# Attention stage: each low half of a weight made in two operations of 128x512 instead of one of 128x1024

## The chip, the cores and the metric

The kernel runs on the 8 cores of one Trainium2 chip. Every core computes 256 of the 2048 output rows on its own; nothing is exchanged between the cores. The time is that of the slowest core, in device microseconds (us).

## The reference, cut to what matters

One layer with three causal mixers on the same modulated, normalised input `h`; the stage that changes computes mixer A, the gates, the merge and the output:

```python
# per head, strictly causal, block by block
z = q @ k.T * scale
a = exp(log_sigmoid(z) + log_surv)      # log_surv: log of the product of (1 - sigmoid(z)) of later keys
o_a = a @ v
y_a = o_a * silu(z_a)
merged = (sigmoid(g_a) * (y_a @ w_branch[0]) + sigmoid(g_b) * (y_b @ w_branch[1])
          + sigmoid(g_c) * (y_c @ w_branch[2]))
y = merged @ w_out
out = standardize(alpha * x + (1 + gate) * y) * ln_g + ln_b
```

All is float32. The gates `g_a`, `g_b`, `g_c` are products of `h` with columns of `w_in`.

## The kernel before

Every product with a weight is made of three TensorE passes over values split into a rounded high part and a low part that holds the rest (`three_passes`). The weights come in units of 128x2048, each in two pieces of 128x1024 (512 KB). A piece goes this way: a DMA puts it into `w_raw`; ScalarE writes its high part (`w_hi`, L70, `split_high`); VectorE or GpSimd writes raw minus high (`w_lo`, L76, `split_low`). Piece 0 is VectorE's, piece 1 is GpSimd's. `w_raw` has one buffer for each piece, `w_hi` and `w_lo` have two for each (even and odd units), so the next load of a piece waits until the low half of the unit before is made (`after(sp, w_lo_done[piece], ...)` in `load_piece`, L1530).

The last stage, `attention_and_output`, weaves two kinds of work. The attention of 8 heads is cut into 64 parts of 128 queries by up to 512 keys. Slot n of the program holds, by engine:

- TensorE: scores of part n (`c_z`, L1580, L1586), some 3.25 steps of the weight products (`c_acc`, L84), the transposes of part n-2 (`c_t`, L1592), and in every second slot the product with the values (`c_o`, L1606) of parts n-4 and n-3, which waits for the low half of part n-3;
- ScalarE: the two sigmoids of part n, the high half of part n-2 (`c_aT_hi`, L1693), then the weights' `w_hi` and the gates' sigmoids that fall to the slot;
- VectorE: the scan of part n (`c_left`, L1774), the low half of part n-2 (`c_aT_lo`, L1781), then the weights' `w_lo`, then the banks it has to take (L1800, L1803);
- GpSimd: a copy of one column (`c_left`, L1902), the multiply of part n (`c_hit`, L1905), then the weights' `w_lo` and additions.

Each engine works through its list in this order; no scheduler moves anything. A unit is 16 steps, about 5 slots. In the slot that holds step `UNIT_START[i] + 2` VectorE makes the low half of piece 0 of unit i+1; at step +6 GpSimd makes that of piece 1; the SyncE queue asks for the pieces of unit i+2 at +3 and +7 and also carries the loads of the heads' keys (L1535) and values (L1540), in one line. `LATE` is 14: from unit 14 on VectorE makes both pieces.

The lines that tie it together:

```python
if s == UNIT_START[i] + 2:
    split(i + 1)                                    # VectorE, before
if s == UNIT_START[i] + 6 and i + 1 < LATE:
    split(i + 1)                                    # GpSimd, before
after(sp, w_lo_done[piece], max(u for u in range(i) if home(u) == home(i)))   # SyncE: load of unit i
pe.wait_ge(lo_done, QBLK * (c + 1))                 # TensorE, ahead of c_o
```

Of the kernel before, what the change touches and what calls it, by code (L numbers as in the profile page):

```python
# [18 lines left out]
F32 = mybir.dt.float32  # L19
F32R = mybir.dt.float32r  # L20
ACT = mybir.ActivationFunctionType
ALU = mybir.AluOpType
# [25 lines left out]
PIECE = UC_ALL // 2  # L48
# [12 lines left out]
def after(eng, sem, value):  # L61

    if value > 0:
        eng.wait_ge(sem, value)
# [8 lines left out]
def split_low(w, place, unit, piece, engine):  # L73

    cols = slice(piece * PIECE, (piece + 1) * PIECE)
    return engine.tensor_tensor(w["lo"][unit % 2][:, cols], w["raw"][place][:], w["hi"][unit % 2][:, cols].bitcast(F32),  # L76
                                ALU.subtract)


def three_passes(nc, out, w_hi, w_lo, h_hi, h_lo, start, stop, weights_first=True):  # L80
# [1273 lines left out]
def keys_of(u):  # L1354

    _, j, b = ATT[u]
    return KC - OWN + (b + 1) * P if j == NKC - 1 else KC
# [21 lines left out]
UNIT_START = [min(s for s in range(NSTEPS) if BANKS[C_STEP[s][0]][0] == i) for i in range(len(C_UNITS))]  # L1379
# [6 lines left out]

STORES = [(0, slice(0, D)), (1, slice(0, D // 2)), (1, slice(D // 2, D))]
LATE = C_UNITS.index(U_BRANCH) - 2
PAIRS = KD // 2
TAIL = 8  # L1390

# [13 lines left out]
def steps_in(n):  # L1405
    return range(steps_until(n - 1) if n else 0, steps_until(n))


def attention_and_output(nc, sem, g, w, par, x, w_all, scr, out):

    with ExitStack() as ctx:
# [35 lines left out]
        w_loaded, w_hi_done, w_lo_done = [s_(f"w_loaded{i}") for i in range(2)], s_("w_hi_done"), [s_(f"w_lo_done{i}") for i in range(2)]  # L1447
# [31 lines left out]
        def home(i):  # L1479

            return 2 if i in PREFETCHED else 1 if i in IN_KEYS else 0

        def raw_of(i):
            return (w, keys_raw, spare_raw)[home(i)]
# [12 lines left out]
        def branch(n):  # L1497

            i, _, pair, _ = BANKS[n]
            return (C_UNITS[i] - U_BRANCH) // 2, pair  # L1500
# [17 lines left out]
        def _(sp):  # L1518
            def load_piece(i, piece):
                if i == PREFETCHED[0]:  # L1520

                    sp.wait_ge(by_dve, sum(BANKS[n][1] != "gate" for n in range(BANK_OF["branch"][-PAIRS])))
                elif i == IN_KEYS[0]:
# [156 lines left out]
        def _(act):  # L1680
# [29 lines left out]
            def take(n):  # L1710
# [9 lines left out]
                elif kind == "branch" and branch(n)[0] == 0:  # L1720
                    pair = branch(n)[1]
                    act.wait_ge(summed, PAIRS + pair + 1)
                    nc.scalar.activation(m_hi[:, 2 * pair:2 * pair + 2, :], total[:, 2 * pair:2 * pair + 2, :], ACT.Copy).then_inc(m_hi_done, 1)
# [27 lines left out]
        def _(dve):  # L1751
# [8 lines left out]
            def scan(u):  # L1760

                width = keys_of(u)
                to, miss = left[u % LEFTS], z_ps[u % 2]
                if u == 0:
                    dve.wait_ge(set_up, 2)
                after(dve, a_done, u - LEFTS + 1)
                after(dve, carried, carries(u - QBLK))
                if ATT[u][1] == NKC - 1:
                    start = 1.0
                else:  # L1770
                    dve.wait_ge(scanned, u - QBLK + 1)
                    start = left[(u - QBLK) % LEFTS][:, 0:1]
                dve.wait_ge(sig_done, u + 1)
                nc.vector.tensor_tensor_scan(to[:, 0:width][:, ::-1], miss[:, 0:width][:, ::-1], hit[u % HITS][:, 0:width][:, ::-1], start,  # L1774
                                             ALU.mult, ALU.bypass).then_inc(scanned, 1)
# [13 lines left out]
            def take(n):  # L1789
                i, kind, arg, _ = BANKS[n]  # L1790
                bank = acc[n % 2]
                if kind == "branch":
# [6 lines left out]
                    if b == 1:  # L1799
                        nc.vector.tensor_tensor(total[:, two, :], bank[:], gate, ALU.mult).then_inc(by_dve, 1)  # L1800
                        return
                    after(dve, summed, count - PAIRS - 1)
                    nc.vector.tensor_tensor(tmp[n % 2][:], bank[:], gate, ALU.mult).then_inc(by_dve, 1)  # L1803
                    if b == 0:

                        dve.wait_ge(by_dve, sum(BANKS[m][1] != "gate" for m in range(n + 1)))
                        dve.wait_ge(summed, PAIRS + pair)
                        nc.vector.tensor_tensor(total[:, two, :], total[:, two, :], tmp[n % 2][:], ALU.add).then_inc(summed, 1)
                        if pair == PAIRS - 1:
                            dve.wait_ge(m_lo_done, pair)  # L1810
# [46 lines left out]
            def split(i):  # L1857
                dve.wait_ge(w_hi_done, 2 * (i - 1) + 1)
                split_low(raw_of(i), 0, i, 0, nc.vector).then_inc(w_lo_done[0], 1)

            def split_second(i):
                dve.wait_ge(w_lo_done[1], i - 1)
                dve.wait_ge(w_hi_done, 2 * (i - 1) + 2)
                split_low(raw_of(i), 1, i, 1, nc.vector).then_inc(w_lo_done[1], 1)

            split(1)
            for n in range(SLOTS):
                if n < NA:
                    scan(n)
                if 0 <= n - LAG < NA:  # L1870
                    low(n - LAG)
                hd, u = divmod(n - PER_HEAD - LAG - 3, PER_HEAD)
                if u == 0 and hd % 2 == 1 and 0 <= hd < HEADS:
                    gated(hd // 2)
                for s in steps_in(n):
                    for i in range(1, len(C_UNITS) - 1):
                        if s == UNIT_START[i] + 2:
                            split(i + 1)
                        if s == UNIT_START[i] + (4 if i + 1 == len(C_UNITS) - 1 else 10) and i + 1 >= LATE:
                            split_second(i + 1)  # L1880
                    bank, r = C_STEP[s]
                    if BANKS[bank][1] == "out" and r % KD == KD - 1:
                        output_rows(bank, r // KD)
                    elif r == 2 * BANKS[bank][3] - 1:
                        take(bank)

        @block.gpsimd
        def _(pool):
            nc.gpsimd.memset(later[:].bitcast(F32), 0.0).then_inc(later_made, 1)
            nc.gpsimd.tensor_copy(ident_r[:], ident[:]).then_inc(later_made, 1)  # L1890
            pool.wait_ge(later_made, 2)

            nc.gpsimd.affine_select(out=later[:], in_=later[:].bitcast(F32), compare_op=ALU.is_gt, fill=FAR, base=0,
                                    pattern=[[-1, P]], channel_multiplier=1).then_inc(later_made, 1)

            def weights(u):
                width, to = keys_of(u), left[u % LEFTS]
                if ATT[u][1] < NKC - 1:
                    pool.wait_ge(scanned, u - QBLK + 1)
                    if u == QBLK:  # L1900
                        pool.wait_ge(set_up, 2)
                    nc.gpsimd.tensor_copy(to[:, KC:KC + 1], left[(u - QBLK) % LEFTS][:, 0:1]).then_inc(carried, 1)  # L1902
                    pool.wait_ge(carried, carries(u))
                pool.wait_ge(scanned, u + 1)
                nc.gpsimd.tensor_tensor(hit[u % HITS][:, 0:width], hit[u % HITS][:, 0:width], to[:, 1:width + 1], ALU.mult).then_inc(a_done, 1)  # L1905

            def split(i):
                pool.wait_ge(w_hi_done, 2 * (i - 1) + 2)
                split_low(raw_of(i), 1, i, 1, nc.gpsimd).then_inc(w_lo_done[1], 1)

            def low_ya(pair):
                pool.wait_ge(ya_hi_done, pair + 1)
                nc.gpsimd.tensor_tensor(ya_lo[:, pair, :], ya[pair % 2][:], ya_hi[:, pair, :].bitcast(F32), ALU.subtract).then_inc(ya_lo_done, 1)

            def take(n):
                if BANKS[n][1] != "branch" or branch(n)[0] == 1:
                    return
                if branch(n)[0] == 0:
                    if branch(n)[1] < PAIRS - 1:
                        low_merged(pool, branch(n)[1])  # L1920
                    return
                b, pair = branch(n)
                two = slice(2 * pair, 2 * pair + 2)
                pool.wait_ge(by_dve, sum(BANKS[m][1] != "gate" for m in range(n + 1)))
                nc.gpsimd.tensor_tensor(total[:, two, :], total[:, two, :], tmp[n % 2][:], ALU.add).then_inc(summed, 1)

            split(1)
            for n in range(SLOTS):
                if n < NA:
                    weights(n)  # L1930
                hd, u = divmod(n - PER_HEAD - LAG - 1, PER_HEAD)
                if u == 3 and hd % 2 == 1 and 0 <= hd < HEADS:
                    low_ya(hd // 2)
                for s in steps_in(n):
                    for i in range(1, len(C_UNITS) - 1):
                        if s == UNIT_START[i] + 6 and i + 1 < LATE:
                            split(i + 1)
                    bank, r = C_STEP[s]
                    if r == 2 * BANKS[bank][3] - 1:
                        take(bank)  # L1940
# [67 lines left out]
```

## Time and profile before

| | |
|---|---|
| median of 3 runs | 814.01 us (806.11 to 828.45) |
| profiled execution | 811.26 us; its slowest core, core 2, has a span of 809.5 us |
| spans of the other cores | 795.8 to 805.1 us |
| TensorE busy on core 2 | 752.1 us, 93% of the span |
| VectorE, ScalarE, GpSimd busy | 445.3, 334.5, 224.5 us |
| attention part of the last stage | from about 572 to 752 us on core 2 |

A span runs from the core's first to its last instruction; the execution's own time is 1.8 us longer than the longest span. All trace times are microseconds from the core's start.

### The profile page before, as it was taken

What the parts mean: (1) busy time and instruction counts of PE and PEld (TensorE: products, weight loads), DVE (VectorE), ACT (ScalarE), POOL (GpSimd) and SP (SyncE); (2) the same over time, 40 slices, a digit from 0 to 9 for tenths busy, and PEclk for the clock granted to TensorE, in tenths of its full rate; (3) what the DMA queues carried; (4) which work ended last, traced back from release to release, by engine and by line L of the source; (5) the groups of instructions that cost most, each with busy time, mean ns of one, the idle gap of its engine ahead of it and who ended that gap; (6) DMA issues with size and microseconds to landing.
All of it is one profiled execution on the core that took longest, in us unless ns stands there. A gap on an engine that the chain in (4) does not pass through costs nothing. (4 is left out here: it accounts for less than half of the span.)

```text
span 809.5 us, 13562 instructions; the slowest of 8 cores (795.8 to 809.5 us)
## 1 busy us (share of the span) xinstructions
PE 752.1 (93%) x5476; PEld 706.1 (87%) x5476; DVE 445.3 (55%) x636; ACT 334.5 (41%) x549; POOL 224.5 (28%) x231
## 2 busy tenths in 40 slices
PE   3779889989999999999999899998899999999986
PEld 2657669989999889998899899998899999999985
DVE  5787454133333340023400299959587887888567
ACT  4455633222112121121211332354477788777431
POOL 0000012200302130011300364401376767696110
PEclk9789999989999999999999999999999999999999
DMA  8994743754423011020110458493567595682481
GB/s 246 325 309 85 131 152 105 208 183 144 169 92 104 2 26 41 1 66 1 22 44 2 159 171 218 141 250 121 144 172 187 143 225 146 191 236 80 157 234 52
DMA packets 52704, 111.01 MB, mean 137 GB/s; under 512 B 4897, under 2 KB 26401, under 8 KB 51618
## 3 DMA queue, kind: packets, MB, share of 16 engines
q1 hardware_dynamic: 38816, 90.22, 39.0%
q10 hardware_dynamic: 13826, 19.93, 8.6%
q8 instruction: 43, 0.70, 0.4%
q14 instruction: 19, 0.16, 0.1%
HBM read 89.16 MB, written 18.87 MB: 133 GB/s over the span
## 5 line engine op out<-in xcount | busy, mean ns | idle before, releaser
L84 PE MATMUL a_acc<-w_hi,a_hp_hi 128*128 128x256 f32 x448 | 130.4, 291 | 4.0 <-DVE a_ev L699 4.0
L84 PE MATMUL a_acc<-w_hi,a_hp_lo 128*128 128x256 f32 x448 | 128.0, 286 | 0.0
L84 PE MATMUL a_acc<-w_lo,a_hp_hi 128*128 128x256 f32 x448 | 127.8, 285 | 0.0
L76 POOL TENSOR_TENSOR w_lo<-w_raw,w_hi 128x1024 fp32r<-128x1024 f32 x25 | 61.3, 2452 | 168.1 <-ACT w_hi L70 168.1
L84 PE MATMUL a_acc<-a_hp_hi,w_hi 128*128 128x512 f32 (+1 forms) x256 | 99.8, 390 | 5.1 <-DVE a_hp_lo L684 5.1
L84 PE MATMUL a_acc<-a_hp_hi,w_lo 128*128 128x512 f32 (+1 forms) x256 | 95.9, 375 | 0.0
L84 PE MATMUL a_acc<-a_hp_lo,w_hi 128*128 128x512 f32 (+1 forms) x256 | 95.8, 374 | 0.0
L84 PEld LDWEIGHTS a_acc<-w_hi,a_hp_hi 128*128 128x128 f32 x448 | 86.2, 192 | 4.2 <-DVE a_ev L699 4.2
L1905 POOL TENSOR_TENSOR c_hit<-c_hit,c_left 128x512 f32<-128x512 f32 (+1 forms) x64 | 75.3, 1178 | 45.4 <-DVE c_left L1774 43.9
L84 PEld LDWEIGHTS a_acc<-w_lo,a_hp_hi 128*128 128x128 f32 x448 | 86.2, 192 | 0.0
L84 PEld LDWEIGHTS a_acc<-w_hi,a_hp_lo 128*128 128x128 f32 x448 | 86.0, 192 | 0.0
L70 ACT ACTIVATE w_hi<-w_raw 128x1024 fp32r<-128x1024 f32 x66 | 67.8, 1054 | 32.3 <-PE b_acc L84 13.9
L84 PE MATMUL b_acc<-ho_hi,w_hi 128*128 128x256 f32 (+1 forms) x256 | 73.8, 288 | 6.6 <-DVE w_lo L76 3.8
L76 DVE TENSOR_TENSOR w_lo<-w_raw,w_hi 128x1024 fp32r<-128x1024 f32 x41 | 62.6, 1536 | 18.2 <-ACT w_hi L70 17.8
L1774 DVE TENSOR_TENSOR_SCAN c_left<-c_z,c_left,c_hit 128x512 f32<-128x512 f32 x48 | 61.4, 1279 | 20.3 <-ACT c_z L1687 15.4
L84 PE MATMUL b_acc<-ho_hi,w_lo 128*128 128x256 f32 (+1 forms) x256 | 72.2, 282 | 0.0
L84 PE MATMUL b_acc<-ho_lo,w_hi 128*128 128x256 f32 (+1 forms) x256 | 72.0, 281 | 0.0
L84 PEld LDWEIGHTS a_acc<-a_hp_hi,w_hi 128*128 128x128 f32 x256 | 49.8, 195 | 13.3 <-DVE a_hp_lo L684 6.0
L84 PE MATMUL c_acc<-ho_hi,w_hi 128*128 128x256 f32 x192 | 55.0, 286 | 2.4 <-PEq L1951 2.4
L84 PEld LDWEIGHTS a_acc<-a_hp_hi,w_lo 128*128 128x128 f32 x256 | 49.4, 193 | 8.9
L84 PEld LDWEIGHTS a_acc<-a_hp_lo,w_hi 128*128 128x128 f32 x256 | 49.7, 194 | 7.3
L804 DVE COPY state<-a_st 128x128 f32<-128x128 f32 x4 | 1.0, 286 | 99.6 <-PE a_st L370 99.6
(262 smaller groups left out, 1889.1 us busy)
## 6 DMA issues: line engine op xcount, KB each, us to landing
w_raw<-in_w_all SPq DMA_DIRECT2D x66, 512.0 KB, 5.5
a_wm<-in_w_mod SPq DMA_DIRECT2D x16, 512.0 KB, 17.6
values<-a_ev ACTq DMA_DIRECT2D x32, 256.0 KB, 2.0
b_raw<-in_w_all SPq DMA_DIRECT2D x16, 512.0 KB, 4.6
a_arena<-in_x SPq DMA_DIRECT2D x12, 512.0 KB, 8.3
keys<-a_ev ACTq DMA_DIRECT2D x24, 256.0 KB, 4.7
a_arena<-in_w_mod SPq DMA_DIRECT2D x8, 512.0 KB, 4.3
k_hl<-keys SPq DMA_DIRECT2D x8, 512.0 KB, 8.0
```

Of the source, the lines that this page charges most:

```text
L70: return nc.scalar.activation(w["hi"][unit % 2][:, cols], w["raw"][place][:], ACT.Copy)
L76: return engine.tensor_tensor(w["lo"][unit % 2][:, cols], w["raw"][place][:], w["hi"][unit % 2][:, cols].bitcast(F32), ALU.subtract)
L84: mm = nc.tensor.matmul(out, a, b, start=start and n == 0, stop=stop and n == 2)
L804: nc.vector.tensor_copy(state[:, 2 * b + hd, :], st_ps[hd][:, 0:P]).then_inc(state_done, 1)
L1774: nc.vector.tensor_tensor_scan(to[:, 0:width][:, ::-1], miss[:, 0:width][:, ::-1], hit[u % HITS][:, 0:width][:, ::-1], start, ALU.mult, AL ...
L1905: nc.gpsimd.tensor_tensor(hit[u % HITS][:, 0:width], hit[u % HITS][:, 0:width], to[:, 1:width + 1], ALU.mult).then_inc(a_done, 1)
```

## The change

For units 2 to 13 of the last stage (the 12 units that are split while the attention runs, below `LATE`) each low half is made by two operations of 128x512. VectorE makes the first at step +2 and the second at step +6; GpSimd makes the first at step +6 and the second at step +10. Only the second raises `w_lo_done`. The high halves, the later units and all other stages are as before.

```diff
+def split_low_half(w, place, unit, piece, half, engine):
+    size = PIECE // 2
+    cols = slice(piece * PIECE + half * size, piece * PIECE + (half + 1) * size)
+    return engine.tensor_tensor(w["lo"][unit % 2][:, cols], w["raw"][place][:, half * size:(half + 1) * size],
+                                w["hi"][unit % 2][:, cols].bitcast(F32), ALU.subtract)
...
+HALVED = LATE
...
+            def split_half(i, half):
+                dve.wait_ge(w_hi_done, 2 * (i - 1) + 1)
+                part = split_low_half(raw_of(i), 0, i, 0, half, nc.vector)
+                if half:
+                    part.then_inc(w_lo_done[0], 1)
...
                         if s == UNIT_START[i] + 2:
-                            split(i + 1)
+                            if i + 1 < HALVED:
+                                split_half(i + 1, 0)
+                            else:
+                                split(i + 1)
+                        if s == UNIT_START[i] + 6 and i + 1 < HALVED:
+                            split_half(i + 1, 1)
...
+            def split_half(i, half):
+                pool.wait_ge(w_hi_done, 2 * (i - 1) + 2)
+                part = split_low_half(raw_of(i), 1, i, 1, half, nc.gpsimd)
+                if half:
+                    part.then_inc(w_lo_done[1], 1)
...
                         if s == UNIT_START[i] + 6 and i + 1 < LATE:
-                            split(i + 1)
+                            split_half(i + 1, 0)
+                        if s == UNIT_START[i] + 10 and i + 1 < LATE:
+                            split_half(i + 1, 1)
```

What stands in a row on VectorE around the split of unit 5 (slots 18 and 19; the scan of a part, the low half of another, in turn; here the scan is written with the name it has in the program, SCALAR_TENSOR_TENSOR). Before:

```order
L1774 SCALAR_TENSOR_TENSOR c_left<-c_z0,c_left,c_hit 128x512
L1781 TENSOR_TENSOR c_aT_lo0<-c_t0,c_aT_hi0 128x3x128
L76 TENSOR_TENSOR w_lo1<-w_raw0,w_hi1 128x1024
L1774 SCALAR_TENSOR_TENSOR c_left<-c_z1,c_left,c_hit 128x512
L1781 TENSOR_TENSOR c_aT_lo0<-c_t1,c_aT_hi0 128x4x128
L1800 TENSOR_TENSOR c_total<-c_acc0,c_gates 128x512
```

and now, with the lines 9 further down in the file:

```order
L1783 SCALAR_TENSOR_TENSOR c_left<-c_z0,c_left,c_hit 128x512
L1790 TENSOR_TENSOR c_aT_lo0<-c_t0,c_aT_hi0 128x3x128
L84 TENSOR_TENSOR w_lo1<-w_raw0,w_hi1 128x512
L1783 SCALAR_TENSOR_TENSOR c_left<-c_z1,c_left,c_hit 128x512
L1790 TENSOR_TENSOR c_aT_lo0<-c_t1,c_aT_hi0 128x4x128
L84 TENSOR_TENSOR w_lo1<-w_raw0,w_hi1 128x512
L1809 TENSOR_TENSOR c_total<-c_acc0,c_gates 128x512
```

Half of the work that stood ahead of the second scan and the second low half now stands behind them.

On GpSimd, around the split of unit 4 (slots 14 and 15). Before:

```order
L1905 TENSOR_TENSOR c_hit<-c_hit,c_left 128x512
L76 TENSOR_TENSOR w_lo0<-w_raw1,w_hi0 128x1024
L1902 COPY c_left<-c_left 128x1
L1905 TENSOR_TENSOR c_hit<-c_hit,c_left 128x512
L1905 TENSOR_TENSOR c_hit<-c_hit,c_left 128x384
```

and now:

```order
L1925 TENSOR_TENSOR c_hit<-c_hit,c_left 128x512
L84 TENSOR_TENSOR w_lo0<-w_raw1,w_hi0 128x512
L1922 COPY c_left<-c_left 128x1
L1925 TENSOR_TENSOR c_hit<-c_hit,c_left 128x512
L84 TENSOR_TENSOR w_lo0<-w_raw1,w_hi0 128x512
L1925 TENSOR_TENSOR c_hit<-c_hit,c_left 128x384
```

The multiply of the next part now comes between the halves, and the signal that frees `w_raw` comes behind it. The distance between the halves is one slot for most units and two for some: on VectorE for units 7, 8 and 9 (slots 27 and 29, 32 and 34, 37 and 39), on GpSimd for units 10, 11 and 12 (slots 43 and 45, 48 and 50, 53 and 55).

## Rows read from the trace of the kernel before

**Rows 1.** Span and granted TensorE clock of two cores.

```profile
core 2: 809.5 us, clock 0.981
core 3: 805.1 us, clock 0.984
```

**Rows 2.** Busy time in stretches of the attention, core 2 (engine columns, clock, DMA).

```profile
core 2: us, PE busy (x) PEld busy (x) DVE busy (x) ACT busy (x) POOL busy (x), PEclk, DMA share, GB/s
...
652.00:692.00 40.00, 40.00 (x312) 38.56 (x311) 32.75 (x35) 32.24 (x59) 28.39 (x31) 1.00 0.77 186
...
sum 180.00, PE 177.09 PEld 169.52 DVE 144.87 ACT 135.09 POOL 127.65; mean PE 35.42 PEld 33.90 DVE 28.97 ACT 27.02 POOL 25.53
```

**Rows 3.** TensorE's waits, 572 to 750 us: total, times, longest.

```profile
PE c_o L1606 <- DVE c_aT_lo L1781: 2.1, 4, 0.8
PEld c_o L1606 <- DVE c_aT_lo L1781: 3.9, 8, 1.0
```

**Rows 4.** Timeline of TensorE: the three longest of these waits.

```profile
629.39 0.39 PE L1606 MATMUL c_o<-c_aT_hi,v_hl 128*128 128x256 f32 x1 [0.77 <-DVE c_aT_lo L1781]
693.06 0.39 PE L1606 MATMUL c_o<-c_aT_hi,c_v_hl 128*128 128x256 f32 x1 [0.74 <-DVE c_aT_lo L1781]
746.31 0.38 PE L1606 MATMUL c_o<-c_aT_hi,c_v_hl 128*128 128x256 f32 x1 [0.40 <-DVE c_aT_lo L1781]
```

**Rows 5.** Timeline of VectorE ahead of the first of them.

```profile
624.96 0.53 DVE L1781 TENSOR_TENSOR c_aT_lo<-c_t,c_aT_hi 128x384 fp32r<-128x384 f32 x1
625.41 2.15 DVE L76 TENSOR_TENSOR w_lo<-w_raw,w_hi 128x1024 fp32r<-128x1024 f32 x1
627.48 1.27 DVE L1774 TENSOR_TENSOR_SCAN c_left<-c_z,c_left,c_hit 128x512 f32<-128x512 f32 x1
628.67 0.66 DVE L1781 TENSOR_TENSOR c_aT_lo<-c_t,c_aT_hi 128x512 fp32r<-128x512 f32 x1
```

**Rows 6.** Timeline of GpSimd at the same place.

```profile
625.19 1.28 POOL L1905 TENSOR_TENSOR c_hit<-c_hit,c_left 128x512 f32<-128x512 f32 x1 [1.59 <-DVE c_left L1774]
626.42 1.18 POOL L1902 COPY c_left<-c_left 128x1 f32<-128x1 f32 x1
```

**Rows 7.** The low halves by shape, 572 to 740 us: ns min/median/max.

```profile
L76 DVE TENSOR_TENSOR w_lo<-w_raw,w_hi x13: 1216/1582/2150, 573.8 to 729.4; 128x1024 fp32r<-128x1024 f32 x13
L76 POOL TENSOR_TENSOR w_lo<-w_raw,w_hi x13: 2372/2388/2448, 574.8 to 733.9; 128x1024 fp32r<-128x1024 f32 x13
```

**Rows 8.** Operations of 128x512: VectorE in the stage before, and GpSimd's multiplies.

```profile
505.45 0.69 DVE L1207 TENSOR_TENSOR b_k_left<-b_k,b_suf 128x512 f32<-128x512 f32 x1
...
L1905 POOL TENSOR_TENSOR c_hit<-c_hit,c_left x64: 863/1276/2186, 579.8 to 745.8; 128x512 f32<-128x512 f32 x56, 128x384 f32<-128x384 f32 x8
```

**Rows 9.** SyncE's waits from 560 us, and landing times of `w_raw`, 572 to 750.

```profile
SPq L1530 <- DVE w_lo L76: 111.0, 19, 10.1
...
DMA to landing us min/median/max: 3.6/5.4/8.6
```

**Rows 10.** Two loads of `w_raw`: issue at 652.0 and 685.5 us, issue to landing.

```profile
L1530 SPq DMA_DIRECT2D w_raw<-in_w_all x1: 2972/2972/2972, 652.0 to 652.0; - x1
DMA to landing us min/median/max: 8.6/8.6/8.6
...
L1530 SPq DMA_DIRECT2D w_raw<-in_w_all x1: 328/328/328, 685.5 to 685.5; - x1
DMA to landing us min/median/max: 5.2/5.2/5.2
```

**Rows 11.** Timeline of ScalarE: the high halves that read these two loads.

```profile
661.84 1.06 ACT L70 ACTIVATE w_hi<-w_raw 128x1024 fp32r<-128x1024 f32 x1
...
691.15 1.07 ACT L70 ACTIVATE w_hi<-w_raw 128x1024 fp32r<-128x1024 f32 x1
```

**Rows 12.** Core 3: a high half that waited for its load, and TensorE's next wait.

```profile
658.33 1.06 ACT L70 ACTIVATE w_hi<-w_raw 128x1024 fp32r<-128x1024 f32 x1 [0.60 <-DMA w_raw<-in_w_all]
...
662.42 0.39 PE L1606 MATMUL c_o<-c_aT_hi,c_v_hl 128*128 128x256 f32 x1 [0.44 <-DVE c_aT_lo L1781]
```

## The prediction

> **What bounds the kernel now.** I read the spans first: core 2 sets the time with 809.5 us at a mean clock of 0.981 [rows 1], and the execution as a whole took 811.26 us. Then the stretches of the attention, since the change touches nothing else: in 180 us TensorE is busy 177.1 us, VectorE 144.9, ScalarE 135.1, GpSimd 127.7, at full clock from 612 us on, and in the 40 us from 652 on TensorE shows no idle time at all [rows 2]. So TensorE is the bound, and an operation on VectorE or GpSimd costs or gains only where TensorE waits for it. The waits say where that is: eight waits of its weight loads, 3.9 us together, all of `c_o` for the low half of an attention part; the matmuls' own four (2.1 us) are the same places seen behind the pipeline [rows 3]. That 3.9 us is the whole stake on the gain side. The three longest are at 629.39, 693.06 and 746.31 us [rows 4].
>
> The first of them shows the mechanism. VectorE had 2.15 us of `w_lo` at 625.41, then the scan, then the low half that ended at 629.33 and let TensorE go on [rows 5]. The operation takes 1.22 us where nothing disturbs it (the least of 13) [rows 7]; here GpSimd was in a multiply of 1.28 us from 625.19 to 626.47, and GpSimd's next copy of one column then took 1.18 us, until VectorE was through [rows 6]. So an operation of either kind here keeps the other engine out until it ends: of the 2.15 us some 1.0 is that wait (626.47 less 625.41).
>
> **The first half on VectorE (12 of them).** An operation of 128x512 with two inputs in SBUF takes 0.69 us [rows 8], the whole 1.22: the first half is 0.53 us shorter. It stands in the same slot as the whole did, so the wait for the multiply is the same. Where the `w_lo` stands in an even slot it lies directly ahead of the scan and the low half that the next `c_o` needs: the units 3, 5, 8, 10 and 12. Two of these are the long waits at 629.39 (unit 5) and 693.06 (unit 10); each can shrink by 0.53 us, 1.06 together. The third, at 746.31, belongs to unit 14, which stays whole. The other waits of rows 3 are 3.9 less the three long ones (about 1.0, 1.0 and 0.4 or a little more) = 1.4 us over five places; two of them lie behind units 3 and 8, and I give them 0.25 us. Gain: 1.3 us. Upper bound: all of 3.9 less the third's 0.4 to 0.6 = 3.3 us.
>
> **The second half on VectorE (12).** It stands one slot later (two for units 7, 8, 9). In sum the two halves take 1.38 us where the whole took 1.22, 0.16 us more, and the second has to get past GpSimd once more: from nothing to a full multiply, 1.28 us. In an odd slot it stands behind the low half that `c_o` needs, and the next scan has a slot in which to catch up; that costs nothing. In an even slot (units 2, 4, 6, 8, 11 and 13: slots 4, 14, 24, 34, 48, 58) it now stands directly ahead of a needed scan. The first half moved 0.53 us out of the same chain a slot or two earlier, so the least loss is 0.16 us each. The most is 0.69 + 1.28 = 1.97 us, if the chain there had no slack and none of the earlier relief were left. I take 0.3 us for five of the six (behind unit 8's, slot 36, the trace shows no wait at all): the nearest row is the mean blocking, 1.58 less 1.22 = 0.36 us at the median of 13 [rows 7], partly absorbed. Loss: 1.5 us; bounds 0 and, with half of the places at their worst, 6 us.
>
> **The halves on GpSimd (24 for 12).** The whole takes 2.39 us [rows 7], a multiply of 128x512, the nearest row of that size, 1.09 to 1.28 [rows 8]: the sum stays about the same, 2.2 to 2.6. TensorE's waits name GpSimd nowhere in rows 3; the multiplies have a slot to spare. A multiply that stood behind 2.39 us of weights now stands behind 1.2, the one after it behind another 1.2. I cost this at nothing, either way: what hides it is the distance of two slots between a multiply and its transposes, and if that cover were gone it would be a wait of up to 1.2 us in a unit.
>
> **What is queued behind the later signals.** `w_lo_done` frees `w_raw`. SyncE already waits for it: 111 us in 19 waits for VectorE's alone, so each load starts when the signal comes, and a later signal is a later load, one for one [rows 9]. Behind the waiting load stand the next piece, keys and values; these are asked for some seven slots ahead, so 3 to 5 us don't reach TensorE. The weights have less. A slot lasts (745.8 - 579.8) / 63 = 2.6 us [rows 8]. Piece 0 is freed one slot later, 2 to 2.6 us, and behind units 7, 8, 9 two slots, some 4.8 us. Piece 1 is freed behind one more multiply and copy, some 1.4 us, and behind units 10, 11, 12 two slots' work, some 4 us. A load lands 3.6 us after its issue at the least, 5.4 at the median, 8.6 at the most [rows 9]. The tight places:
>
> - The load at 652.0 landed at 660.6 [rows 10]; ScalarE took it at 661.84 [rows 11]. Issued at 656.8 it lands between 660.4 and 662.2: 0 to 0.4 us late.
> - The load at 685.5 landed at 690.7 [rows 10]; it was taken at 691.15 [rows 11]. Issued at 686.9 it lands between 690.5 and 692.3: 0 to 1.2 us late.
> - The three loads behind units 10, 11, 12 are issued some 4 us later; with 12 steps between issue and use that were ample for most they come out between on time and 1 us late each.
>
> ScalarE would then stand with the sigmoids of the next part queued behind `w_hi`. Core 3 shows the price: `w_hi` waited 0.60 us for its load at 658.33, and TensorE's next `c_o` waited 0.44 us, where core 2 has no matmul wait [rows 12]. With some 2.5 us of such waits over five to seven places and a price of 0.44/0.60 in general, I put it at 1.5 us after some slack. Bounds: 0 and, with seven places 1.5 us late, 0.73 x 10.5 = 7.7 us.
>
> **The sum.** 811.26 - 1.3 + 1.5 + 1.5 = 812.96, so 813.0 us. The profiled execution lies 2.75 us under the median of the three runs (814.01) and 5 above the lowest (806.11); the sum is made against the profiled one, and the range has to carry that spread.
>
> **A rule weighed.** GpSimd and VectorE kept each other out [rows 5, 6]. The Trainium skill, SBUF — State Buffer, section "Who interferes with whom", says that this is an exclusive lock on a shared port pair, that a VectorE instruction with two SBUF inputs takes part in it and one with at most one does not, and that the order of issue decides who blocks. By that rule the scan and `c_aT_lo`, which read PSUM for one input, never block, and each new half of `w_lo` is one more instruction that can: 12 more on VectorE, 12 more chances on GpSimd. The trace agrees [rows 5, 6] (1.27 us of scan and 0.66 of low half are the undisturbed times, 2.15 is not); taken at its full price it is the rival "blocked twice" below.
>
> **The rivals.**
> 1. *Relief only.* The second halves fall into idle time and the loads stay hidden. For it: in rows 2 VectorE has 35 us of idle time in 180. Against: the tight loads of rows 10 and 11. The time would be 811.26 less 1.1 to 3.3 = 808 to 810 us.
> 2. *Late weights.* ScalarE waits at five to seven of the twelve units for `w_raw`, 1 to 1.5 us each. For it: a margin of 0.45 us at 691.15, and core 3's wait, which is there already. Against: a load issued when the keys' and values' transfers are through is faster (3.6 against 8.6 us), so a part of the delay is got back. It decides from the point where the mean landing moves by over 2 us net. The time: 811.26 - 1.3 + 1.5 + (4 to 7.7) = 815.5 to 819 us: slower than before, though under 2%.
> 3. *Blocked twice.* Each second half on VectorE in an even slot waits out a whole multiply: five places at 1.28 + 0.16 = 1.4 us, 7.2 us together less the gain of 1.3: 811.26 + 5.9, with nothing from the loads, 817 us. Against: the median operation of rows 7 was blocked for 0.36 us only, the multiply starts with VectorE's low half (0.66 us) and has half run down when the half of `w_lo` comes.
> 4. *It does nothing that can be seen*: places of gain and loss differ, but the same 3.9 us remain. 811 us; it lies inside the forecast's own range.
>
> **How the numbers follow.** Forecast with rival 4 (811 to 815): 0.62. Relief only: 0.17. Late weights: 0.14. Blocked twice: 0.07. Two per cent of 814 us is 16 us, about what a measurement of this kernel can tell from no change; no case reaches it in either direction, since the whole gain is 3.3 us and the worst losses added, 6 + 7.7 - 0, are 14. I leave 0.01 for faster and 0.03 for slower. The range: from relief only (808) less 3 for the spread of the runs, to the upper end of late weights (819) plus 1: 805 to 820.
>
> **What the next profile would show.** Right: `w_lo` of 128x512 on VectorE with a minimum near 0.69 us and a median under 1.0; on GpSimd near 1.2. The waits of `c_o` near 629 and 693 us down to about half, new ones of 0.2 to 0.5 us behind slots 4, 14, 24, 48 or 58. ScalarE's waits of `w_hi` for `w_raw` up from none on core 2 to 1 to 4 us in the stretch. The stage about as long as before, within 3 us. Wrong: if TensorE's waits for `c_aT_lo` all but vanish and ScalarE never waits for a load, it is rival 1; if the waits for loads come to over 5 us, rival 2; if VectorE's halves have a median over 1.3 us, rival 3. What would break the whole argument is a TensorE wait of another kind, for instance for a weight's `w_lo` at a unit's start: between the second half on GpSimd and the piece's first use lie at least 8 steps, some 6 us, so I don't expect it.

## The result and the profile after

Over 21 runs each the changed kernel took 815.81 us in the median (810.31 to 864.81), the kernel before 810.95 us. The ratio is 1.0075, with a 95% interval of 1.0051 to 1.0100: slower by 6.1 us of 811 (4.1 to 8.1). The ratio is taken over the executions in which neither die ran slow, and is therefore not that of the two medians. The time lies in the range that was given; the forecast itself, a time that can't be told from that of before, does not hold: the loss is small and real.

Core 4 is the slowest one here. Span and clock, which answer to [rows 1]:

```profile
core 2: 808.2 us, clock 0.985
...
core 4: 810.9 us, clock 0.981
```

The spans of single cores move by 10 us from run to run in stages that nothing here touches. The attention alone does not. I take as its stretch, on each core, the time from the first sigmoid of part 0 to the end of the last `c_o`. Before, seven cores have 174.6 to 174.7 us and core 3, which waited for a load [rows 12], 175.2. After, they have 177.6 to 182.5, the median 179.5: 4.8 us more, 7.8 on the worst. On core 4 the two ends read so (a group's starts, first and last), for 182.5 us:

```profile
L1694 ACT ACTIVATE c_hit<-c_z x64: 478/597/617, 572.8 to 744.7; 128x512 f32<-128x512 f32 x56, 128x384 f32<-128x384 f32 x8
...
L1615 PE MATMUL c_o<-c_aT_lo,c_v_hl x64: 273/280/421, 603.1 to 755.0; 128*128 128x256 f32 x60, 128*128 128x128 f32 x4
```

Who waited on core 4, 572 to 750 us (total, times, longest), answering to [rows 3]:

```profile
PEld c_o L1615 <- DVE c_aT_lo L1790: 9.4, 10, 2.6
PE c_o L1615 <- DVE c_aT_lo L1790: 7.1, 8, 2.4
ACT w_hi L70 <- DMA w_raw<-in_w_all: 6.2, 5, 2.5
...
PEld c_z L1589 <- DMA k_hl<-keys: 0.6, 1, 0.6
...
PE c_acc L92 <- POOL w_lo L84: 0.4, 1, 0.4
```

TensorE's waits for the low halves of the attention have grown from 3.9 to 9.4 us. ScalarE waits five times for a load of `w_raw`, where this core had no such wait before. The last two rows are new as well. TensorE waits 0.6 us for a head's keys, which the prediction held to be asked for early enough; this happens on core 4 alone. And it waits for the low half of a weight; this happens on seven of the eight cores.

The low halves of the weights, answering to [rows 7] (ns min/median/max):

```profile
L84 DVE TENSOR_TENSOR w_lo<-w_raw,w_hi x24: 693/1250/1690, 581.3 to 733.2; 128x512 fp32r<-128x512 f32 x24
L84 POOL TENSOR_TENSOR w_lo<-w_raw,w_hi x24: 1265/1300/1751, 585.1 to 738.4; 128x512 fp32r<-128x512 f32 x24
```

Undisturbed, half an operation takes 0.69 us on VectorE, as [rows 8] had it, but its median is 1.25: two halves take 2.5 us where the whole took 1.58. Over eight cores the first halves last 1.13 us in the mean, the second 1.34. On GpSimd the second halves take 1.29 us and the first 1.69 in the mean, since VectorE's second half falls into the same slot (1.29 in `pool_halves` below, where VectorE has no second half).

The costliest place on core 4 shows both things. First TensorE and ScalarE:

```profile
616.12 0.58 PE L1615 MATMUL c_o<-c_aT_hi,c_v_hl 128*128 128x256 f32 x1 [2.39 <-DVE c_aT_lo L1790]
```

```profile
612.04 1.06 ACT L70 ACTIVATE w_hi<-w_raw 128x1024 fp32r<-128x1024 f32 x1 [2.46 <-DMA w_raw<-in_w_all]
```

and VectorE between them:

```profile
611.02 1.47 DVE L84 TENSOR_TENSOR w_lo<-w_raw,w_hi 128x512 fp32r<-128x512 f32 x1
614.20 1.28 DVE L1783 TENSOR_TENSOR_SCAN c_left<-c_z,c_left,c_hit 128x512 f32<-128x512 f32 x1 [1.72 <-ACT c_z L1696]
615.40 0.67 DVE L1790 TENSOR_TENSOR c_aT_lo<-c_t,c_aT_hi 128x512 fp32r<-128x512 f32 x1
```

ScalarE stood for 2.46 us with the sigmoids of the next part queued behind `w_hi`; the scan waited for them, and `c_o` for what follows the scan. The load that came late was issued at 602.72 (SyncE's row, then its landing):

```profile
L1539 SPq DMA_DIRECT2D w_raw<-in_w_all x1: 334/334/334, 602.7 to 602.7; - x1
...
DMA to landing us min/median/max: 9.3/9.3/9.3
```

Its counterpart on the same core before:

```profile
L1530 SPq DMA_DIRECT2D w_raw<-in_w_all x1: 334/334/334, 600.3 to 600.3; - x1
...
DMA to landing us min/median/max: 7.6/7.6/7.6
```

This load is piece 1 of unit 4. Measured from the high half of unit 3's piece 0 (593.08 before, 593.57 after), the issue is 2.0 us later (7.2 to 9.15) and the flight, issue to landing, 1.7 us longer: 3.6 us of lateness, against a margin of 1.2 us (it landed at 607.9 and was taken at 609.15). The later issue is the same on all cores. The longer flight is not: the median of eight cores for this load is 7.2 us before and after (6.3 to 8.1 before, 6.8 to 9.3 after).

The wait had a second price. Core 4's windows show TensorE's granted clock right behind it (columns as in [rows 2]):

```profile
616.00:620.00 4.00, 3.88 (x18) 3.69 (x19) 1.51 (x3) 0.70 (x2) 3.26 (x3) 0.57 0.14 18
```

The clock is 1.00 in the 4 us before and in the 4 us behind; in these 4 us its mean is 0.57, so for most of them it was at the lower of its two levels, 1.2 GHz. TensorE had just stood for the 2.39 us above. The same happened on core 7 at 701 to 705 us (0.57), behind a wait of `c_o` of 1.8 us, and on no other core of this run in the stretch, nor on any core before. The sum of TensorE's waits (of its weight loads, as in the rows with PEld) accounts for the rest of the stretch: stretch less waits is 170.3 to 170.4 us on all cores before and 170.2 to 170.4 on six cores after, but 172.0 and 171.8 on cores 4 and 7. So each fall of the clock cost some 1.6 us, and the two cores that had one are the two longest (182.5 and 182.3).

### The profile page after: what moved, and what is told of

It reads as the page before. It is cut to its first block and busy times, and to the rows that moved or that the text cites. A ratio compares the mean times of both kernels' runs of the same rounds, so it can differ in the third digit from the quotient of the medians.

```text
span 810.9 us, 13586 instructions; the slowest of 8 cores (803.4 to 810.9 us)
## 1 busy us (share of the span) xinstructions
PE 752.7 (93%) x5476; PEld 705.8 (87%) x5476; DVE 453.4 (56%) x648; ACT 334.1 (41%) x549; POOL 226.1 (28%) x243
## 5 line engine op out<-in xcount | busy, mean ns | idle before, releaser
L76 POOL TENSOR_TENSOR w_lo<-w_raw,w_hi 128x1024 fp32r<-128x1024 f32 x13 | 32.3, 2487 | 166.7 <-ACT w_hi L70 166.7
L92 PEld LDWEIGHTS b_acc<-ho_hi,w_hi 128*128 128x128 f32 x256 | 50.0, 195 | 5.7 <-issue 5.2
```

The costliest lines, as they stand in the source:

```text
L92: mm = nc.tensor.matmul(out, a, b, start=start and n == 0, stop=stop and n == 2)
```

## The experiments

Ten of the twelve kernels are compared by the ratio of times and, since that has an interval of 0.3 to 0.6% to either side, all twelve by the stretch and the waits of all eight cores of one profiled run. "Floor" is the wait of `c_o` at a slot that all cores without a late load share to within 0.02 us. The largest stretch of `late_loads`, `dve_halves`, `half_loads`, `gam_raw` and `odd_slots` holds a fall of the clock like the two above.

| kernel | ratio (95%) | stretch, median of 8 cores (range) | ScalarE's waits for `w_raw`, median |
|---|---|---|---|
| before | 1 | 174.7 (174.6 to 175.2) | 0.0 |
| the change | 1.0075 (1.0051 to 1.0100) | 179.5 (177.6 to 182.5) | 4.8 |
| late_loads | 1.0061 (1.0016 to 1.0105) | 177.8 (176.1 to 179.8) | 3.1 |
| same_slot | 0.9984 (0.9932 to 1.0035) | 176.6 (176.5 to 178.8) | 0.6 |
| dve_halves | 1.0055 (1.0006 to 1.0104) | 178.2 (177.5 to 181.1) | 2.4 |
| pool_halves | 0.9988 (0.9927 to 1.0048) | 176.9 (176.4 to 178.0) | 2.0 |
| no_loads | 1.0055 (1.0020 to 1.0089) | 176.5 (176.4 to 176.5) | 0.0 |
| gam_raw | 1.0073 (1.0034 to 1.0112) | 178.1 (176.5 to 182.9) | 1.8 |
| two_units | 1.0010 (0.9976 to 1.0045) | 174.6 (173.9 to 175.4) | 0.5 |
| odd_slots | 1.0035 (0.9999 to 1.0070) | 176.8 (174.5 to 179.7) | 2.1 |
| no_loads_whole | none, one run | 174.7 (174.6 to 175.5) | 0.0 |
| no_loads_odd | none, one run | 174.5 (174.4 to 174.6) | 0.0 |
| half_loads | 1.0034 (0.9991 to 1.0077) | 177.6 (176.9 to 180.8) | 1.9 |
| two_moved | 0.9993 (0.9945 to 1.0042) | 173.8 (173.8 to 175.6) | 0.4 |

**late_loads.** The loads alone made late, in the kernel before:

```diff
-                    after(sp, w_lo_done[piece], max(u for u in range(i) if home(u) == home(i)))
+                    u = max(u for u in range(i) if home(u) == home(i))
+                    after(sp, w_lo_done[piece], u)
+                    if 2 <= u < LATE:
+                        if piece == 0:
+                            sp.wait_ge(a_done, slot_of(UNIT_START[u - 1] + 6) + 1)
+                        else:
+                            sp.wait_ge(scanned, slot_of(UNIT_START[u - 1] + 10) + 2)
```

> The kernel before, with whole low halves where they were; only the SyncE queue waits longer ahead of each load of w_raw behind units 2 to 13: for piece 0 until the multiply of the slot in which the change has its second half, for piece 1 until the scan of the slot after it. Those events end within some 0.3 us of the second halves' own ends, so every load is asked for as late as in the changed kernel and nothing else moves. Theory A (the change costs 0.75% because the loads of w_raw come too late and ScalarE waits for them): ratio 1.004 to 1.008, ScalarE waits for w_raw 3 to 6 us a core in the attention. Theory B (it costs what it does because the second halves on VectorE stand ahead of scans that TensorE needs): 0.999 to 1.001.

Core 0's waits:

```profile
PEld c_o L1616 <- DVE c_aT_lo L1791: 7.0, 11, 1.5
...
ACT w_hi L70 <- DMA w_raw<-in_w_all: 3.7, 4, 1.4
```

The stretch grows by 3.1 us and the ratio's interval lies above 1. Late loads are a cause by themselves, with no halved operation in the program; they are some two thirds of the 4.8 us. The loads were not all as late as in the change, though, and not within the 0.3 us expected: piece 1 of unit 13 was issued 7.3 us after the high half of that piece of unit 12, in the change 9.65 and before 4.1. The waits also stand elsewhere: summed over the cores, unit 13 has 0.5 us of ScalarE's waits here and 11.8 in the change, piece 1 of unit 12 has 5.9 and 0.8. So the edit shows that late loads cost time, and only roughly how much those of the change cost.

**same_slot.** Both halves one behind the other, VectorE's at +2, GpSimd's at +6:

```diff
                                 split_half(i + 1, 0)
+                                split_half(i + 1, 1)
...
-                        if s == UNIT_START[i] + 6 and i + 1 < HALVED:
-                            split_half(i + 1, 1)
...
                             split_half(i + 1, 0)
-                        if s == UNIT_START[i] + 10 and i + 1 < LATE:
                             split_half(i + 1, 1)
```

> The changed kernel with both halves in one slot, one behind the other: VectorE both at +2, GpSimd both at +6. The loads are freed nearly as in the kernel before (0.2 us later on VectorE, nothing on GpSimd); the number of operations is that of the change. Theory A: ratio 0.999 to 1.002. Theory B: the same. Theory C (the cost is that of more operations, each of which has to get past the other engine once more): 1.004 to 1.008, with a sum of the two halves on VectorE over 2 us where the whole took 1.6.

The ratio is that of A and B. The stretch isn't quite: 2.0 us more. The long waits stay (1.07 and 1.04 us) and one of 0.81 appears behind slot 52; on core 0 the transposes wait 0.9 us for GpSimd's multiply. So more operations cost 1.9 us by themselves, on the cores with no late load too, but not as C has it: VectorE's halves take 22.5 us in the sum, 29.7 in the change, and the whole ones took 19.9; a pair takes 1.9 us, not over 2.

**dve_halves and pool_halves.** Each engine's part alone (`split(i + 1)` at +6 on GpSimd; `HALVED = 0` for VectorE).

> VectorE's part of the change alone; GpSimd makes its piece whole at +6. Theory A: only piece 0's loads are late, and only that behind unit 7 has a margin under 3 us: ratio 1.000 to 1.003, waits of TensorE for the low half of attention parts up by under 2 us. Theory B: nearly all of the cost, 1.004 to 1.008.

> GpSimd's part of the change alone; VectorE makes its piece whole at +2. Theory A: piece 1's loads are the late ones, 1.003 to 1.006, ScalarE's waits for w_raw 2 to 5 us, at the pieces 1 of units 4, 8, 10 and 13 above all. Theory B: 0.998 to 1.001, since nothing moves on VectorE.

By the ratios theory B would do for both, as A would for `late_loads`; they are too coarse to tell. By the stretch neither theory alone fits. VectorE's part costs 3.5 us of the stretch, GpSimd's 2.2, and both have late loads. With `pool_halves` every floor behind slots 4 to 48 is that of before, and only behind slots 52 and 58 there is something new; TensorE's wait for GpSimd's half of a weight is there, 0.56 us, and with `dve_halves` it isn't. With `dve_halves` the floors of the change are there already: 1.26 us before the `c_o` of slot 6, 0.79 before that of slot 26.

**no_loads and no_loads_whole.** The changed kernel and the one before without the loads of units 3 to 13:

```diff
             def load_piece(i, piece):
+                if 2 < i < LATE:
+                    return
...
```

(The count that the waits for `w_raw` go by is lowered to match.)

> The changed kernel without the loads of units 3 to 13 in the last stage, so that their high and low halves are made of unit 2's numbers (these units' products are therefore not the reference's); no operation of any engine but SyncE moves. ScalarE can't wait for w_raw there. What is left of the change is the order on VectorE and GpSimd. From the least waits of the eight cores in the traces so far: attention stretch (first sigmoid of part 0 to the last c_o) 176.5 to 177.3 us on every core alike, where the kernel before has 174.7 and the changed one 177.6 to 182.5. If lateness of the loads were the whole cost (theory A alone): 173.5 to 174.7. If it were none of it (theory B alone): 179.5.

> The kernel before without the loads of units 3 to 13 in the last stage (their products use unit 2's numbers), as the control for no_loads. If the loads of the kernel before cost nothing on seven of eight cores, as its trace says, every core has an attention stretch of 174.6 to 174.8 us, and the 176.5 of no_loads is the price of the halves' order alone. If leaving out loads speeds up something else too, it is below 174.5.

The waits of core 0 with the halves, and then with whole operations:

```profile
PEld c_o L1617 <- DVE c_aT_lo L1792: 5.7, 9, 1.3
...
PEld c_acc L92 <- POOL w_lo L84: 0.6, 1, 0.6
```

```profile
PEld c_o L1608 <- DVE c_aT_lo L1783: 3.9, 8, 1.0
```

All eight cores have 176.4 to 176.5 us with the halves, seven have 174.6 to 174.7 without: the order costs 1.8 us by itself. The control shows that on these seven cores leaving out the loads changes nothing else. Core 5 has 175.5 us with no load to be late, by one more wait of 0.75 us behind slot 52. There VectorE's low half took 2.15 us and GpSimd's multiply beside it 1.1; on the other seven VectorE's took 1.22 and the multiply 2.2. The two operations start within 0.03 us of each other on every core, and which of them stands seems to be settled by that. The rest, 179.5 less 176.5 = 3.0 us (6.0 on the worst core), is the loads; `late_loads` gave 3.1 from the other side, an agreement that is in part luck, since its waits stand elsewhere.

**no_loads_odd.** As `no_loads`, VectorE's second halves out of the even slots:

```diff
...
+SECOND_AT = {slot_of(UNIT_START[i - 1] + 6) | 1: i for i in range(2, HALVED)}
...
+                if n in SECOND_AT:
+                    split_half(SECOND_AT[n], 1)
...
-                        if s == UNIT_START[i] + 6 and i + 1 < HALVED:
-                            split_half(i + 1, 1)
```

> no_loads with VectorE's second halves moved out of even slots (4, 14, 24, 34, 48, 58) into the odd slot behind; the number of operations and the other engines' order stay. Theory B' (a second half costs because it stands directly ahead of a scan whose low half the next c_o needs): the waits behind slots 4, 14, 24 and 58 (1.26, 0.84, 0.79, 0.88 us with no_loads) fall to the 0.4 or less of the kernel before, the stretch to 173.0 to 174.0 us. Theory C' (it costs because each more operation has to get past GpSimd once more, wherever it stands): 176.0 to 176.5 still.

```profile
PEld c_o L1624 <- DVE c_aT_lo L1799: 2.5, 7, 0.6
PEld c_acc L92 <- POOL w_lo L84: 1.7, 1, 1.7
```

The floors fall from 1.26, 0.84, 0.79 and 0.88 us to 0.43, 0, 0.17 and 0, with the same 24 operations, little shorter (27.8 us in the sum, 29.9 with `no_loads`). B' holds: what a second half costs is its place. C' is out. The stretch misses the expectation by half a microsecond: TensorE's wait for GpSimd's half of unit 11, second row, grew from 0.6 to 1.7 us. That unit is a branch unit, whose piece 1 is used 2 steps in, and its second half stands two slots behind the first.

**gam_raw.** The changed kernel with a second buffer for piece 1 in odd units:

```diff
+        def place(i, piece):
+            return 3 if piece and 2 < i < LATE and i % 2 else home(i)
+        in_gam = dict(w, raw=[w["raw"][0], gam])
...
```

> The changed kernel with a second buffer for piece 1: units 3, 5, 7, 9, 11 and 13 load it into the tile gam, which is idle until the end of the stage, so a load of piece 1 waits for the low half of two units before. Piece 0 as in the change. Theory A with the size read so far: ScalarE's waits for w_raw fall from a median of 4.8 us to under 2 (what is left is piece 0, behind unit 7 above all), the stretch from a median of 179.5 to 177 to 178 us; ratio to the kernel before 1.001 to 1.005. Theory B: as the change, 179 us.

The medians came out as expected, but the ratio did not (1.0073): cores 1 and 4 have 182.9 and 181.0 us, with 3.8 and 3.9 us before the `c_o` of slot 16. Unit 4's piece 1, asked for 1.5 us behind piece 0 and not 3.9, travels together with it and the keys: its flight was 12.9 and 13.0 us on these two cores, 8.6 to 11.2 on the others, and 6.8 to 9.3 in the change. Behind these waits the granted clock fell as it did above, on cores 1, 4 and 6 (stretch less waits 171.8 to 172.6 us, 170.2 to 170.3 on the others). A buffer moves the jam; it does not remove it.

**half_loads.** Each load of units 3 to 13 in two DMAs, the first freed by the first half:

```diff
...
+                    for half in range(2):
+                        sp.wait_ge(w_lo_done[piece] if half else first_done[piece], i - 1 if half else i - 2)
...
+                        sp.dma_start(raw_of(i)["raw"][piece][:, some], w_all[C_UNITS[i], :, cols]).then_inc(loaded(i, piece)[0], 16)
...
```

> The changed kernel with each load of units 3 to 13 cut into two DMAs of 128x512 (256 KB), the first of which waits only for the first half's operation. If lateness is the distance from the last signal to the landing, the second DMA lands sooner than a whole one would: ScalarE's waits for w_raw fall from a median of 4.8 us to 1 to 3, the stretch from 179.5 to 177 to 178.5 us. If it is that weights, keys and values run into one another, the same bytes in the same time: 179 us or more.

As the first reading has it: ScalarE's waits 1.9 us, the stretch 177.6, so that two thirds of the loads' share come back (179.5 to 177.6, floor 176.5).

**two_units, odd_slots and two_moved.** What is left if only the good side is taken: halves for units 5 and 10 alone (`HALVED = (5, 10)`), or whole operations moved to the odd slot behind:

```diff
+ODD_SLOTS = {slot_of(UNIT_START[i - 1] + 2) | 1: i for i in range(2, LATE + 1)}           # odd_slots
+ODD_SLOTS = {slot_of(UNIT_START[i - 1] + 2) + (i in (5, LATE)): i for i in range(2, LATE + 1)}   # two_moved
...
```

> VectorE's halves for units 5 and 10 alone (slots 18 and 19, 42 and 43: first half in an even slot, second in an odd one), GpSimd whole, all else as before. Its loads have 5 us and more of margin. Both theories: the two long waits of c_o (1.0 us each) fall to 0.45 each, a new one of up to 0.2 behind slot 20; the stretch 173.6 to 174.0 us against 174.7; ratio 0.997 to 1.001, which the time can hardly tell and the trace can.

> The kernel before with VectorE's whole low half moved, for units whose split falls into an even slot (3, 5, 8, 10, 12 and 14), into the odd slot behind it, where it stands after the low half that the next c_o needs; all others stay; no halves. Theory B in this direction: the waits of c_o behind units 3, 5, 8, 10 and 14 (0.17, 1.01, 0.17, 0.98, 0.65) go, the stretch is 172 to 173 us against 174.7, ratio 0.995 to 1.000. If what I take for the effect of the slot is only the blocking by GpSimd's multiply, the waits move to the next c_o and the stretch stays within 0.3 us of 174.7.

> The kernel before with VectorE's whole low half of units 5 and 14 alone moved into the odd slot behind (18 to 19, 62 to 63): the two whose load behind them has room or none follows. From odd_slots: the waits of 1.01 and 0.65 us behind them go, one of 0.17 comes behind slot 20, no load is late: stretch 173.1 to 173.4 us on every core against 174.7, ratio 0.996 to 1.001.

`two_units`: the long waits fall to 0.47 and 0.45 us as expected and 0.19 comes behind slot 20, but the stretch is 173.9 on three cores only. On four of the others a load behind unit 10 comes late, by 0.7 to 0.8 us; core 1 has 174.7 with no wait of ScalarE for a load that the trace shows, by the wait behind slot 52 (0.56 us) and 0.24 more behind slot 48. `odd_slots`: all five waits go to zero, as the slot has it and the blocking would not; the stretch is longer all the same on most cores, because unit 4's piece 1, queued behind the later piece 0 and the keys, comes late (flight 10.2 us in the median instead of 7.2), and on four cores the clock fell behind that wait. But core 7, where it does not come late, has 174.5 us, not the 172 to 173 expected: what was won comes back as waits for GpSimd's multiply (2.1 us in six places, 0.2 before) and 0.35 us before the `c_o` of slot 30. Moving the operation moves the wait more than it removes it. Core 6:

```profile
PEld c_o L1613 <- DVE c_aT_lo L1788: 4.6, 6, 3.2
...
ACT w_hi L70 <- DMA w_raw<-in_w_all: 3.0, 1, 3.0
```

`two_moved`, with the two moves that looked free, has the shortest stretch of all that compute the reference, 173.8 us on five cores, 0.9 under before; it was expected at 173.1 to 173.4. All cores have a wait that was not expected, 0.35 us before the `c_o` of slot 30, and five have a late load after all, three of which are longer for it (174.0 to 175.6). Its ratio, 0.9993, can't be told from 1. No version is shown to beat the kernel before.

## Why the prediction failed, point by point

The mechanisms were named; what failed are sizes in the sum. The second halves on VectorE and the late weights were each put at 1.5 us and measured 3.1 and 3.0, and GpSimd's halves were put at nothing and cost 0.6.

- **What bounds the kernel.** Held: nothing but TensorE's waits counts, and the change's cost is found there.
- **First halves, gain 1.3 us.** Held. The floors behind slots 8, 18, 32 and 42 were 0.17, 1.01, 0.17 and 0.98 us; they are 0, 0.45, 0 and 0.45: 1.4 us.
- **Second halves on VectorE, loss 1.5 us.** Four of the five slots were the right ones, the size was not. The floors (`no_loads` against before) rise by 0.91, 0.78, 0.38 and 0.80 us behind slots 4, 14, 24 and 58 and by 0.23 at slot 22: 3.1 us. Behind slot 48 they rise by 0.03 only; slot 22 stands behind unit 5's second half in the odd slot 19, where the text put the cost at nothing. I took 0.3 for each from the blocking of the whole operation at the median, 0.36 us, and assumed part of it absorbed; a second half lasts 1.34 us in the mean, 0.65 over its undisturbed time. Where VectorE had no slack, as the 0.37 and 0.41 us that TensorE already waited there told, every bit of it reaches TensorE.
- **Halves on GpSimd at nothing.** Wrong by some 0.6 us: not the multiply but the second half itself is late, for the branch unit 11 (0.56 us, in `pool_halves` as in `no_loads`). The text said that no such wait was to be expected since 8 steps lie between; GpSimd runs behind TensorE there by more than that.
- **Late weights, 1.5 us.** The mis-sized term: 3.0 us on the median core, 6.0 on the worst, inside the bounds of 0 to 7.7 and at the place that rival 2 named. ScalarE's waits came to 4.8 us on the median core where the text counted on 2.5, and 3.0 of them reached TensorE: 0.63 for each, less than the 0.73 taken from core 3. The flights were not what was wrong; those of units 3 to 13 took 5.5 us in the mean over eight cores before and 5.0 after, shorter, as rival 2's own objection had it. Three things were.
  - The delay at the last of the three loads behind units 10, 11 and 12, piece 1 of unit 13, was put at some 4 us. Counted from the high half of unit 12's piece 1 it was issued 9.65 us later instead of 4.1, so 5.5 us late. Its flight shrank from 6.3 to 4.5 us, and ScalarE still waited 1.2 to 1.7 us on every core, the largest wait of all.
  - Piece 1 of unit 4 was not among the tight places, and seven cores wait for it. It goes behind piece 0 and the keys. Asked for late alone (`pool_halves`), it took 5.3 us in the median instead of 7.2, which gave the delay back. With piece 0 late as well (the change) it took 7.2 again, and with piece 0 alone late (`dve_halves`) 9.9. What was asked for shortly ahead of a load decides its flight.
  - I worked out the margins of core 2 only, and they are the largest of the eight: 2.6 us for unit 4's piece 1 against 0.8 to 1.9, 1.3 for unit 8's piece 0 (the load at 652.0) against 0 to 0.9. The metric takes the slowest of eight, and the lateness differs from core to core. On the two worst cores a fall of TensorE's clock behind a long wait, a cost that the sum did not have at all, added 1.6 us.
- **The rule weighed.** The medians above bear the mark of the exclusive lock that the Trainium skill states on its page SBUF — State Buffer, section "Who interferes with whom": 1.25 us for 0.69 on VectorE, and 1.69 us in the mean for GpSimd's first halves (1.29 alone) where VectorE's half is in the way. The rival built on it named the right slots; its full price of 1.4 us at five places was not reached. The text's own sign of being right, a median under 1.0 us for VectorE's halves, was missed too (1.25).
- **The sum.** -1.4 + 3.1 + 0.6 + 3.0 = 5.3 us on the median core instead of +1.7. Two small waits of before are gone with the change, that of the scores in slot 6 and that of the transposes in slot 17, 0.2 us each; that makes 4.9, against 4.8 read. The worst core has 7.8: 6.2 of waits and 1.6 of the clock. The 6.1 us of the ratio lie between. That -1.3 was right did not help: each of the two loss terms is double its estimate.

## What to carry to other kernels

An operation that only one engine's order fixes costs by its place ahead of what others wait for: before it is cut in two, look where the second part falls, and ask at every place whether a wait stands there already, since then all of it counts. Moving the last use of a buffer back by one slot is a change to the loads: take the margin of every load on every core, and look at what was asked for just ahead of it. In a kernel timed by its slowest core, a stretch that is equal to 0.1 us on eight cores is worth more than the total time. Take the bound engine's waits off it core by core: what is left was 170.1 to 170.6 us in every run here, and where it was more the clock had fallen. A spread in the waits was here nearly always the sign of transfers.

## What was not expected of the hardware

- A GpSimd copy of one column took 0.18 us alone and 0.6 to 1.2 us when VectorE's subtraction of two SBUF operands had started ahead of it; 24 such operations of 128x512 in place of 12 of 128x1024 raised VectorE's time for the same elements from 19.9 to 29.7 us, far more than the 12 x 0.16 of a second start.
- The same 512 KB load took 3.3 to 10.5 us from issue to landing in the stretch before, by what else was in flight, and up to 13.0 in `gam_raw`.
- Behind some of TensorE's waits the granted clock fell (2.4 us on core 4 and 1.8 on core 7 of the change) and behind others of like length it did not (1.8 us on core 3 of the change, 2.1 on core 2 of `dve_halves`). What decides it stays open.
- How ratios and stretches agree in detail stays open: `no_loads` has a ratio of 1.0055 for 1.8 us of stretch, which is 0.2%; its interval begins at 1.0020.
